# Attention in steps of two halves with a fused mask pass, expert slots placed by matmul, and the experts' loop under grouped conditions

**Profiler page.** One profiled execution on the slowest core, in us unless ns is written; L12 is line 12 of the kernel. 1 busy time (PEld: TensorE's weight loads), 2 busy tenths in 40 slices (PEclk: granted clock), 3 DMA queues, 4 the chain that ended last, 5 costly groups with the idle time before them and its releaser, 6 DMA issues. The chain is left out here.

```text
span 2864.4 us, 39048 instructions
## 1 busy us (share of the span) xinstructions
PE 2216.0 (77%) x11359; PEld 1644.9 (57%) x11359; DVE 978.0 (34%) x2216; ACT 426.4 (15%) x881; POOL 523.9 (18%) x753
## 2 busy tenths in 40 slices
PE   7999975527999578998222599940999999999970
PEld 4766745407999456776122344410777777777750
DVE  3344416650000344443388256570111111111113
ACT  1111110000000144444000001000111111111111
POOL 0000001002331143222122000025122222222213
PEclk9999976656999589999566699975999999999995
DMA  6011022018884200000413311101899999999973
GB/s 229 29 48 42 24 76 56 29 43 236 284 285 153 89 8 8 4 4 4 188 62 125 113 63 69 52 11 56 315 356 358 351 353 360 358 346 354 358 227 133
DMA packets 167995, 448.21 MB, mean 156 GB/s; under 512 B 32972, under 2 KB 103541, under 8 KB 141337
## 3 DMA queue, kind: packets, MB, share of 16 engines
q1 hardware_dynamic: 108176, 327.50, 30.3%
q0 software_dynamic: 27744, 94.12, 12.4%
q10 hardware_dynamic: 32000, 25.70, 2.9%
HBM read 391.84 MB, written 69.95 MB: 161 GB/s over the span
## 5 line engine op out<-in xcount | busy, mean ns | idle before, releaser
L888 PE MATMUL ph<-pages,weight_room 128*128 128x128 f32 (+1 forms) x2176 | 260.0, 284 | 22.2 <-DMA pages<-o_kv_cmp_prompt 22.2
L888 PEld LDWEIGHTS ph<-pages,weight_room 128*128 128x128 f32 x2176 | 258.4, 201 | 23.3 <-issue 22.8
L2196 PE MATMUL e_pG<-e_gate,e_xT 128*128 128x256 f32 x1072 | 244.9, 382 | 1.3 <-ACT e_xT L2233 0.8
L2196 PE MATMUL e_pG<-e_up,e_xT 128*128 128x256 f32 x1072 | 242.3, 379 | 0.0
L2210 PE MATMUL e_pY<-e_down,e_hT 128*128 128x512 f32 x536 | 241.2, 593 | 0.5 <-ACT e_hT L2250 0.5
L2196 PEld LDWEIGHTS e_pG<-e_up,e_xT 128*128 128x128 f32 x1072 | 203.7, 190 | 27.7
L2196 PEld LDWEIGHTS e_pG<-e_gate,e_xT 128*128 128x128 f32 x1072 | 200.5, 192 | 26.7 <-ACT e_xT L2233 1.2
L2148 POOL DMA_INDIRECT s_acc<-e_y,add_rows x67 | 106.4, 1589 | 572.2 <-ACT e_y L2267 566.6
L2276 DVE TENSOR_TENSOR e_h<-e_silu,e_pG 128x256 f32<-128x256 f32 x67 | 28.2, 421 | 435.5 <-ACT e_silu L2246 435.5
L2210 PEld LDWEIGHTS e_pY<-e_down,e_hT 128*128 128x128 f32 x536 | 96.8, 190 | 96.9 <-issue 96.8
L1166 PE MATMUL att_pO<-v_rows,probsT 128*128 128x128 f32 x1056 | 143.8, 282 | 0.0
(11 more groups left out here) (456 smaller groups left out, 2992.7 us busy)
## 6 DMA issues: line engine op xcount, KB each, us to landing
e_gate<-i_exp_gate SPq DMA_DIRECT2D x67, 1024.0 KB, 6.8
e_up<-i_exp_up SPq DMA_DIRECT2D x67, 1024.0 KB, 8.8
e_down<-i_exp_down SPq DMA_DIRECT2D x67, 1024.0 KB, 7.8
pages<-i_cache_kv_cmp ACTq DMA_DIRECT2D x192, 128.0 KB, 6.4
pages<-i_cache_kv_cmp SPq DMA_DIRECT2D x192, 128.0 KB, 5.5
pages<-i_cache_kv_cmp POOLq DMA_DIRECT2D x128, 128.0 KB, 5.2
w_in_sb<-i_w_in SPq DMA_DIRECT2D x3, 2048.0 KB, 15.9
weight_room<-i_x SPq DMA_DIRECT2D x8, 512.0 KB
```

Of the source, the lines that this page charges most:

```text
L888: mm = nc.tensor.matmul(ph[h][:, kv * P:kv * P + n], w1[:, kv, c], moving(c, kv), start=(c == 0), stop=(c == EC - 1))
L2196: mm = nc.tensor.matmul(pG[u][:, at:at + FE], xT[u][:, c], w[u][:, c], start=(c == 0), stop=(c == DC - 1))
```

**Timings so far.**

| what | value |
|---|---|
| median of 3 runs | 2868.99 us (2868.76 to 2873.95) |
| profiled execution, its time | 2866.09 us |
| its span | 2864.4 us |
| mean granted PE clock | 0.87 of 2.4 GHz |
| PE busy | 2216.0 us, 77% |
| DVE, ACT, POOL busy | 978.0, 426.4, 523.9 us |
| attention's main loop | 977.4 to 1363.0 us of the span |
| router, experts, last stage begin | 1608, 1993 and 2810 us |

**Reference program.**

```python
# prompt attention: 8 query heads, 2 key/value heads, head dim 64; three branches are mixed by gates
# selected branch: here every causal key, since 16 blocks of 64 rows cover 1024 tokens
# window branch: keys from position - 512 to position
s = einsum('bthgd,bkhd->bthgk', q, k) * HEAD_DIM ** -0.5
p = softmax(where(mask, s, -1e30))
o = einsum('bthgk,bkhd->bthgd', p, v)
out = g[0] * o_cmp + g[1] * o_slc + g[2] * o_win
...
# mixture of 64 experts, top 6 for each of 1032 tokens; an expert's tokens fill blocks of 128 slots
slot_tok = full((cap,), n).at[dest].set(tok_sorted)      # free slots point past the tokens
slot_w = zeros((cap,)).at[dest].set(w_sorted)
for i in range(n_blocks):                                # at most 112 blocks
    acc[slot_tok[i]] += swiglu(h[slot_tok[i]], w_gate[e], w_up[e], w_down[e]) * slot_w[i]
hp = layer_norm(ALPHA * hp + acc)
```

**Change tried.**

- `project`: the copy of the turned queries is scaled by -1/8 for the prompt tiles.
- `attend`: a step is now one branch of one head pair, both groups together, and all 64 steps are written out, without hardware loops. `q_staged` is gone: the scores of a group multiply 64 rows. Two masks as wide as the keys are built in SBUF. One operation, `tensor_tensor_reduce`, adds the (sign-turned) mask to the negated scores, writes the sum to SBUF (`probs`) and takes its minimum. The exponential runs in place in SBUF. ACT copies the first 512 turned columns and DVE those beyond. Scores are issued in two parts, the first 512 columns and the rest, with transposes and values of the steps before in between. On ACT the copies of turned rows come ahead of the exponentials (for steps of at most 512 columns: copy, exponential, copy, exponential).
- `route`: no table in DRAM, no indirect DMAs. DVE builds one-hot rows of the slot in its block and of the block, the latter times token + 1 or times the weight, and PE adds up their products over 54 choices, in PSUM. Free slots are then filled in by DVE.
- The semaphores are cleared before `route` instead of before `experts`.
- `experts`: the first pair is written out, pairs 1 to 7 are a loop without a condition around it, and each further group of 8 pairs stands under one condition.
- `finish`: DVE makes all statistics and shifts, then all gains; POOL all 1/std, then all biases.

```diff
-                nc.scalar.copy(k.qrT[:, :, at], pT[:, 1, :].rearrange("p (c r) -> p c r", r=P)[:, :, 0:R])
+                turned = pT[:, 1, :].rearrange("p (c r) -> p c r", r=P)[:, :, 0:R]
+                if R == P:
+                    nc.scalar.activation(k.qrT[:, :, at], turned, ACT.Copy, scale=-SCALE)
...
+        pairs = [(t, c, br) for t in range(NT) for c in range(4) for br in range(2)]
...
+            def scores(s, low, high):
+                t, c, br = pairs[s]
+                for i in range(low, min(n, high), 512):
+                    w = min(512, n - i)
+                    for gr in range(2):
+                        if i == 0 and s:
+                            pe.wait_ge(masked[gr], s)
+                        rows = slice(gr * 64, gr * 64 + 64)
+                        mm = nc.tensor.matmul(pS[gr][:, i // 512, 0:w], k.qrT[rows, c, t * P:(t + 1) * P],
+                                              K[br][rows, k0 + i:k0 + i + w], start=True, stop=True)
+                        if i + w == n:
+                            mm.then_inc(scored[gr], 1)
...
+            for s in range(NP_ + 2):
+                if s < NP_:
+                    scores(s, 0, 512)
+                if 1 <= s <= NP_:
+                    turn(s - 1, 0)
+                if s >= 2:
+                    values(s - 2, 1)
+                if s < NP_:
+                    scores(s, 512, SEQ)
+                if 1 <= s <= NP_:
+                    turn(s - 1, 1)
+                    values(s - 1, 0)
...
+            v.memset(mask_sel[:, 0:SEQ - P], 0.0)
+            v.memset(mask_win[:, P:WK - P], 0.0)
+            v.drain().then_inc(masks_ready, 1)
...
+                nc.vector.tensor_tensor_reduce(Sm[s % 2][gr][:, 0:n], pS[gr][:].rearrange("p a b -> p (a b)")[:, 0:n], mask,
+                                               1.0, -NEG, ALU.add, ALU.min, nm[:, at:at + 1])
+                v.drain().then_inc(masked[gr], 1)
...
+            for s in range(NP_ + 2):
+                if s >= 2:
+                    add_out(s - 2, 0)
+                if 1 <= s <= NP_:
+                    copy_high(s - 1, 0)
+                if s >= 2:
+                    add_out(s - 2, 1)
+                if s < NP_:
+                    mask_and_max(s, 0)
+                if 1 <= s <= NP_:
+                    copy_high(s - 1, 1)
+                if s < NP_:
+                    mask_and_max(s, 1)
...
+                nc.scalar.activation(Sm[s % 2][gr][:, 0:n], Sm[s % 2][gr][:, 0:n], ACT.Exp, bias=nm[:, at:at + 1], scale=-1.0,
+                                     accum_out=L[:, at:at + 1])
...
-            for t in range(NT + 1):
-                g.wait_ge(dest_ready, t + 1)
-                for c in range(TOPK):
-                    g.indirect_dma_start(d["slot_rows"], bass.IndirectOffsetOnAxis(dest[0:R, t, c:c + 1], 0),
-                                         choice[0:R, t, c], None).then_inc(scattered, 16)
...
+            for t, R in enumerate(rows_of):
+                pe.wait_ge(choices_ready, t + 1)
+                for c in range(TOPK):
+                    mm = nc.tensor.matmul(pG[:, 0:2 * NBLK], at_slot[t % 2][0:R, c],
+                                          in_block[t % 2][0:R, c].rearrange("p a n -> p (a n)"),
+                                          start=(t == 0 and c == 0), stop=(t == NT and c == TOPK - 1))
+                mm.then_inc(placed, 1)
...
+            for t, R in enumerate(rows_of):
+                if t >= 2:
+                    v.wait_ge(placed, t - 1)
+                for c in range(TOPK):
+                    nc.vector.tensor_scalar(at_slot[t % 2][0:R, c], io128[0:R], slotf[0:R, t, c:c + 1], None, ALU.is_equal)
+                    for a, value in enumerate((tokf[0:R, t:t + 1], chosen_w[0:R, t, c:c + 1])):
+                        last = nc.vector.tensor_scalar(in_block[t % 2][0:R, c, a], io128[0:R, 0:NBLK], blkf[0:R, t, c:c + 1],
+                                                       value, ALU.is_equal, ALU.mult)
...
+        def pairs_of_blocks(eng, nb, body):
+            body(0, True)
+            with eng.Fori(1, GROUP) as i:
+                body(i, False)
+            with eng.Fori(1, NBLK // 2 // GROUP) as group:
+                with eng.If(nb > group * (2 * GROUP)):
+                    with eng.Fori(0, GROUP) as j:
+                        body(group * GROUP + j, False)
...
-            inv_std(0, P)
             for t, R in enumerate(rows):
-                if t < NT:
-                    inv_std(t + 1, rows[t + 1])
+                inv_std(t, R)
+            for t, R in enumerate(rows):
                 add_bias(t, R)
...
-            for t in range(NT + 3):
+            for t in range(NT + 2):
                 if t <= NT:
                     stats_of(t, rows[t])
-                if 1 <= t <= NT + 1:
+                if t >= 1:
                     shift_of(t - 1, rows[t - 1])
-                if t >= 2:
-                    gain_of(t - 2, rows[t - 2])
+            for t, R in enumerate(rows):
+                gain_of(t, R)
...
+            for s in k.sems[:len(k.sems) // 2]:
+                nc.sync.sem_clear(s)
+            nc.all_engine_barrier()
             for step in steps[5:6]:
                 step(nc, k, d)
         for step in steps[6:]:
-            if step is experts:
-                for s in k.sems[:len(k.sems) // 2]:
-                    nc.sync.sem_clear(s)
-                nc.all_engine_barrier()
             step(nc, k, d)
```

More of the change, by code:

```diff
@@ L1042, in keys, with wide_until @@
             return (t + 1) * P - first_key(t, br)
[L1045 to L1062, removed]
+        def wide_until(s):
+            return sum(keys(t, br) > 512 for t, c, br in pairs[0:s + 1])
         @block.sync
         def _(sp):
-            for dst, src in ((diag, "mask_diag"), (oldest, "mask_neg"), (visn, "cmp_mask"), (vis, "cmp_vis"),
-                             (spread, "spread16"), (slot, "slot_mask")):
-                sp.dma_start(dst[:], d[src]).then_inc(consts, 16)
+            sp.wait_ge(masks_ready, 1)
+            for dst, src in ((mask_sel[:, SEQ - P:SEQ], "mask_diag"), (mask_win[:, WK - P:WK], "mask_diag"),
+                             (mask_win[:, 0:P], "mask_neg"), (visn[:], "cmp_mask"), (vis[:], "cmp_vis"),
+                             (spread[:], "spread16"), (slot[:], "slot_mask")):
+                sp.dma_start(dst, d[src]).then_inc(consts, 16)
             for v_sb, rows in zip(V, (d["kv_sel_prompt"], d["kv_win_all"][0:SEQ])):
@@ new lines, in turn @@
+            def turn(s, gr):
+                n = keys(pairs[s][0], pairs[s][2])
+                pe.wait_ge(exped[gr], s + 1)
+                before = s if gr else s - 1
+                if before >= 0:
+                    pe.wait_ge(copied_a[1 - gr], before + 1)
+                    if wide_until(before):
+                        pe.wait_ge(copied_b[1 - gr], wide_until(before))
+                for i in range(n // P):
+                    mm = nc.tensor.transpose(pT[:, i // 4, (i % 4) * P:(i % 4 + 1) * P], Sm[s % 2][gr][:, i * P:(i + 1) * P],
@@ L1277, in _, with copy_low @@
+            def copy_low(s, gr):
+                n = min(512, keys(pairs[s][0], pairs[s][2]))
+                act.wait_ge(turned_[gr], s + 1)
+                if s >= 1:
+                    act.wait_ge(valued[gr], s)
+                nc.scalar.copy(PT[gr][:, 0:n // P].rearrange("p a b -> p (a b)"), pT[:, 0, 0:n]).then_inc(copied_a[gr], 1)
             act.wait_ge(c_shift, 1)
             nc.scalar.activation(Pc[:], Pc[:], ACT.Exp, scale=SCALE).then_inc(c_exp, 1)
[L1279 to L1280 removed]
+            for s in range(NP_ + 1):
+                wide = s < NP_ and keys(pairs[s][0], pairs[s][2]) > 512
+                if s >= 1:
+                    copy_low(s - 1, 0)
+                if s < NP_ and not wide:
+                    exp(s, 0)
+                if s >= 1:
+                    copy_low(s - 1, 1)
+                if wide:
+                    exp(s, 0)
+                if s < NP_:
+                    exp(s, 1)
@@ L2120, in _, with pair @@
             load_gate_up(1, 1)
-            with sp.Fori(0, NBLK // 2) as i:
+            def pair(i, first):
                 for u in range(2):
@@ L2217, in _, with pair @@
             turn_hidden(0, 0)
-            with pe.Fori(0, NBLK // 2) as i:
+            def pair(i, first):
                 for u in range(2):
@@ L2255, in _, with pair @@
             hidden_turned(0, 0)
-            with act.Fori(0, NBLK // 2) as i:
+            def pair(i, first):
                 for u in range(2):
@@ L2280, in _, with pair @@
             x_half(v, nc.vector.tensor_copy, xT_dve, 1, 1, 1)
-            with v.Fori(0, NBLK // 2) as i:
+            def pair(i, first):
                 for u in range(2):
```

260 lines of the change are left out of this document (110 added, 150 removed).

**After the run.** Change in run time: -3.0%.

The changed kernel takes 2784.1 us (median of 4 runs, 2783.9 to 2785.9) against 2868.9 of the kernel before on the same chip (2868.6 to 2874.0): ratio 0.970, 95% interval 0.9685 to 0.9719, 84.7 us faster. The forecast was 2771 with a range of 2738 to 2810. The profiled execution has a span of 2782.5 us.

What follows compares the result with a forecast made beforehand. PE bounds attention's late tiles; early on the chain from scores to copy does. Terms -66 +1 -22 +0 -17 +1 +5 = -98 from 2869.0 give 2771 us; own range 2750 to 2795, with rivals 2738 to 2810.

Steps and rivals of the forecast that it cites:

- Attention, -66 + 1: Attention: tile savings of 82 us less 16 taken back give -66; two mask fills at the front add 1.
- the likeliest one: Attention: the forecast's own case, a gain of 45 to 85 us, time 2750 to 2795; chance 0.57.
- Tile 3's step: Attention, tile 3: transposes, values, output add, two fused passes and scores sum to 4.4 us, 35 for eight steps.
- Overlap of halves: Attention's scores on 64 rows: whether both groups' passes run together; no row existed, never overlapping would cost 10 us.
- The rival in which the halves overlap fully and the chains cost nothing more: Attention -95 to -105 and router -28, time 2725 to 2740; chance 0.12.
- the slower one: Attention on PE: 256 changes between 64 and 128 rows decide from about 0.45 us each; 2909 at 0.6; chance 0.04.
- Router end, -22: End of router: one-hot operations and PE products replace indirect DMAs, ending about 1965 instead of 1987.4; bounds -30 and -10.
- the 0.18 us per one-hot: Router end: 162 one-hot operations on VectorE at 0.18 us each, 29 us; bounds 0.13 to 0.25, 21 to 41.
- Semaphore clears, 0: Clears of 6 us moved ahead of the router delay its first load as they delayed the experts'; at best -1.
- Experts' loop, -17 + 1: Experts: fewer empty pairs leave the last add's landing at 2793, -17; the group's condition inside the loop costs 1.
- The division of 31.9 us by 22 pairs: Experts' end: 22 empty pairs took PE 31.9 us, 1.45 each; six left and two skips take 10 us.
- Last stage, +5: Last stage: gains and biases exclude each other, so the last bias ends 57 us in, before 51.7; bound -4.

Runs made afterwards that it cites:

- number 1: Kernel before with only the new attention, its scaled copy in the projection and the moved semaphore clears; 2810.7 us, ratio 0.979.
- number 5: Changed kernel with group 0's fused pass ahead of group 1's output add, only in steps of at most 512 keys; 2766.2 us, ratio 0.964.
- number 6: Changed kernel with the narrow-step exchange, plus group 1's value passes ahead of the scores in steps over 512 keys; 2758.0 us, ratio 0.961.
- number 7: The 2758.0 us kernel with group 1's first score passes moved behind group 0's transposes, so halves run apart; 2803.4 us, ratio 0.979.
- Number 9: Changed kernel with one of three router one-hot operations moved from VectorE to ScalarE, PE waiting choice by choice; 2769.9 us, ratio 0.965.
- number 3: Changed kernel with the old experts' loop, one loop over all pairs without group conditions; 2799.6 us, ratio 0.975.
- number 8: Changed kernel with groups of two pairs instead of eight in the experts' loop; 2784.3 us, ratio 0.970.
- number 2: Changed kernel with the old last stage, statistics, gains and biases mixed tile by tile; 2784.6 us, ratio 0.970.

**Why the prediction was right, and where it was off.**

The forecast of -98 was 13 too large, inside the range. The errors of attention, router and experts all go one way; only the last stage's, 3 to 4 us, goes the other and hides a part of them. By its own terms:

- **Attention, -66 + 1, measured -59.4** (number 1, with the moved clears), by the traces -58.6 in the loop and +1.1 in front. The case was the likeliest one (-45 to -85). The durations held: fused passes 0.69 and 1.22 and 0.08 for the accumulator, PE at full clock from tile 2 on. Single tiles were off to both sides: 27.7 instead of 22.5 in tile 0, 39.6 instead of 35 in tile 3, 45.5 instead of 42.5 in tile 4, 50.8 instead of 53.6 in tile 7. The term that was too small is the time between operations. Tile 3's step was summed to 4.4 us, with 0.25 a step taken back, and took 4.9 (39.6 over eight). By the lines above its add is done 2.1 after the scores' end (1.8 in the sum), 0.58 more pass before the fused pass, 0.2 in the step after it (nothing in the sum), and from one fused pass to the next 0.93 (0.85). The new wait of PE on the fused passes was foreseen, and so was its reason, VectorE's order behind the adds. That one exchange of two lines in the narrow steps would take away a part of it wasn't: number 5 shows that this order cost 18 us, and number 6 that another in the wide steps cost 8 more.
- **Overlap of halves.** The prediction had no row for it and took a value between. Both answers occur: together in the selected branch of tile 7, apart in its window branch and in tile 3, depending on whether both fused passes are through. The Trainium skill (TensorEngine Tiling (Array Packing), Key Properties) says that different tiles can load weights and multiply in parallel, and the trace agrees (four passes in 1.13 us, two in 1.12). The drain that it states for a change of tiling mode shows itself only as some 0.1 us a change (number 7), as the earlier trace rows had bounded it, and not as 0.28. The rival in which the halves overlap fully and the chains cost nothing more failed on the chains; the slower one on this price.
- **Router end, -22, measured -12.9** by the trace, 10 to 14 over all traces. The step that failed is the 0.18 us per one-hot. It was taken from one comparison of 64 columns less an overlap, though the upper bound of 0.25 stood beside it. The operations have 128 and 112 columns, and two of three have two operands per partition: 0.20, 0.25 and 0.25, so 37.4 us instead of 29, which is 8 of the 9 us. Number 9 shows that this is the path.
- **Semaphore clears, 0.** Not measured alone. The waits at the two boundaries agree with about nothing: 3.9 more before the router, some 5 less before the experts.
- **Experts' loop, -17 + 1, measured -14 to -15.5** (number 3). The division of 31.9 us by 22 pairs took the whole tail for empty pairs. By the three tails of number 8 it holds a fixed part of about 12 us, and an empty pair costs 0.9. The landing of the last add, which the prediction named as next, isn't yet the bound with groups of eight: the trace has 13.3 us from that add to the next load, where under 12 was named as the sign, and groups of two bring it to 10.9. The Trainium skill (Advanced Engine Details and Errata, Control Flow Timing) gives about 51 ns for a branch and 108 ns for a compare-and-branch, by which a pair (one branch and two conditions, an estimate) would have cost 0.27; the runs show at least three times that.
- **Last stage, +5, measured +1 to +2** by traces and not resolved by medians (number 2). Gains and biases hinder each other as forecast, but not by full exclusion: a gain and a bias side by side take 3.3 us where one after the other they would take 3.56.
- **VectorE's share.** Near 60% of attention's loop was named as a sign; it is 46% (150.2 of 327.0 us). Waits like the 2.25 us above stand between its operations.

The parts: 59.4 + 14 + 12.9 - 2 = 84.3 us, against 84.7 measured. Each of them is known to 1 or 2 us only, so that they meet so closely is in part chance.

**What to carry to other kernels.**

On an engine that serves several chains in order, look at what stands ahead of the operation that frees a shared buffer: an add that waits for another engine held up the fused pass, and with it the overlap of two halves of the array; the exchange that brought 20 us in narrow steps cost 12 in wide ones, so try it by width. Divide a tail by the number of iterations only after taking off what is fixed, best from two runs with different numbers. Cost a new operation by its own columns and operands and not by the nearest short one, since 162 of them multiply an error of 0.05 us to 8.

**What was not expected of the hardware.**

- Two float32 score products of 64 rows, in the two halves of the array, take 1.13 us together at 512 columns, a single one 1.12. A kernel that ran the first passes of the two groups apart in all 64 steps was 45 us slower, 7 of it by an estimate from a clock that stayed low for longer.
- GpSimd's help with an elementwise operation can cost more than it takes over: nine bias adds on it cost 28.4 us beside VectorE's gains, and 11.0 on VectorE itself, with the gains at 11.0 instead of 25.3.
- A VectorE comparison with two operands per partition starts the next one 0.25 us later at 112 columns, one with a single operand 0.20 at 128.
